# Mixer projections of a hybrid encoder: one signal per PSUM bank, copies bank by bank, and latent squares read from SBUF

**Profiler page.** The page is one execution under the profiler, slowest core; times in us unless marked ns, Lnnn a source line. Parts: engine busy times, 40 slices in busy tenths (PEclk is TensorE's granted clock), DMA queues, the critical chain, the costliest instruction groups (busy, mean ns, idle before and its releaser), DMA issues.

```text
span 2891.1 us, 45587 instructions
## 1 busy us (share of the span) xinstructions
PE 2829.2 (98%) x16937; PEld 2645.4 (92%) x16937; DVE 1615.3 (56%) x2157; ACT 984.3 (34%) x1930; POOL 1484.3 (51%) x1189
## 2 busy tenths in 40 slices
PE   8999999999999999999899999999999999999998
PEld 8999977789999999999799998776989999999997
DVE  7533345645765555655793334456467555655557
ACT  4222234532233333333342223354231333333334
POOL 2222233233378888887522222332424788888782
PEclk9999999999999999999999999899999999999999
DMA  5212210021212111211322212100212111111113
GB/s 170 50 38 37 32 39 1 1 97 44 97 30 59 44 58 44 58 44 44 110 90 55 32 31 39 32 1 1 104 60 75 45 53 49 47 54 44 47 55 135
DMA packets 208445, 154.77 MB, mean 54 GB/s; under 512 B 37736, under 2 KB 191992, under 8 KB 207552
## 3 DMA queue, kind: packets, MB, share of 16 engines
q1 hardware_dynamic: 191184, 111.16, 15.0%
q10 hardware_dynamic: 17136, 41.89, 3.8%
HBM read 128.43 MB, written 24.59 MB: 53 GB/s over the span
## 4 chain that ended last, share of the span: by engine, by line
PE 34%; issue 24%; POOLq 23%; POOL 13%; DVE 3%; ACT 2%; DVEq 1%; ACTq 0%; DMA 0%
PE acc L788 8%; PE acc L792 7%; PE acc L791 7%; POOL slab_lo L704 5%; POOLq L721 3%; POOLq L716 3%; POOLq L711 3%; POOL slab_raw L722 2%; POOLq L725 2%; POOLq L728 2%; POOLq L731 2%; POOLq L734 2%; POOL small_lo L704 2%; POOLq L667 1%; POOLq L670 1%
## 5 line engine op out<-in xcount | busy, mean ns | idle before, releaser
L704 POOL TENSOR_TENSOR slab_lo<-slab_raw,slab_hi 128x512 fp32r<-128x512 f32 (+1 forms) x376 | 414.2, 1110 | 98.8 <-ACT slab_hi L1977 63.2
L560 POOL TENSOR_TENSOR slab_hi<-slab_raw,ones 128x1024 fp32r<-128x1024 f32 x63 | 124.3, 1972 | 656.4 <-PE acc L788 458.7
L788 PE MATMUL acc<-act_hi,slab_hi 128*128 128x352 f32 x1296 | 427.9, 330 | 11.2 <-ACT residual L1694 8.7
L792 PE MATMUL acc<-act_lo,slab_hi 128*128 128x352 f32 x1296 | 417.3, 322 | 0.0
L791 PE MATMUL acc<-act_hi,slab_lo 128*128 128x352 f32 x1296 | 416.5, 321 | 0.0
L1977 ACT ACTIVATE slab_hi<-slab_raw 128x512 fp32r<-128x512 f32 (+1 forms) x372 | 193.4, 544 | 395.4 <-DMA slab_raw<-in_w_ffn_in 161.3
L1350 PE MATMUL acc<-act_hi,slab_hi 128*128 128x352 f32 x992 | 322.2, 325 | 0.9 <-ACT small_lo_f L2009 0.5
L1353 PE MATMUL acc<-act_hi,slab_lo 128*128 128x352 f32 x992 | 318.3, 321 | 0.0
L1354 PE MATMUL acc<-act_lo,slab_hi 128*128 128x352 f32 x992 | 318.0, 321 | 0.0
L2763 DVE TENSOR_TENSOR branch<-acc,branch 128x704 f32<-128x704 f32 x288 | 256.7, 891 | 88.4 <-PE acc L1418 74.0
L704 POOL TENSOR_TENSOR small_lo<-slab_raw,small_hi 128x256 fp32r<-128x256 f32 (+1 forms) x224 | 218.3, 978 | 113.8 <-ACT small_hi L1977 80.3
(11 more groups left out here) (514 smaller groups left out, 7301.4 us busy)
## 6 DMA issues: line engine op xcount, KB each, us to landing
slab_raw<-in_w_ffn_in SPq DMA_DIRECT2D x152, 256.0 KB, 3.0
slab_raw<-in_w_in SPq DMA_DIRECT2D x40, 512.0 KB, 4.7
slab_raw<-in_w_ffn_out SPq DMA_DIRECT2D x80, 256.0 KB, 2.6
x_spill<-residual ACTq DMA_DIRECT2D x2, 4224.0 KB, 11.5
residual<-x_spill ACTq DMA_DIRECT2D x2, 4224.0 KB, 12.7
f_spill<-residual ACTq DMA_DIRECT2D x2, 4224.0 KB, 12.4
slab_raw<-in_w_out SPq DMA_DIRECT2D x16, 512.0 KB, 4.3
slab_raw<-in_w_ffn_in SPq DMA_DIRECT2D x12, 512.0 KB, 3.8
```

Of the source, the lines that this page charges most:

```text
L560: pool.tensor_tensor(hi, raw, ONES[:, 0:1].broadcast_to([P, SLAB]), ALU.mult)
L704: pool.tensor_tensor(lo, QUAD[q][:, c0:c1], hi, ALU.subtract).then_inc(unit_ready, 1)
L788: mm = pe.matmul(out, wh, HH[:, x], start=k == 0, stop=False)
L792: mm = pe.matmul(out, wh, HL[:, x], start=False, stop=k == KT - 1)
```

**Timings so far.**

- time, median of 3: 2886.68 us (2886.48 to 2892.9)
- span of the profiled execution (its own time lies in the interval above): 2891.1 us
- granted TensorE clock, mean of the span: 0.991
- TensorE matmul busy: 2829.2 us (98%)
- TensorE weight load busy: 2645.4 us (92%)
- VectorE busy: 1615.3 us (56%)
- ScalarE busy: 984.3 us (34%)
- GpSimd busy: 1484.3 us (51%)

**Reference program.**

```python
def project_inputs(h, pos, w_in, b_gates, g_q_norm, w_uq, g_kv_norm):
    idx = [int(i) for i in np.cumsum(IN_SIZES)[:-1]]
    qm, km, vm, om, gates, cq, ckv, kr = jnp.split(h @ w_in, idx, axis=-1)
    qm = qm.reshape(B, S, M_HEADS, M_DK)
    km = km.reshape(B, S, M_HEADS, M_DK) * (M_DK ** -0.5)
...
    q = (rmsnorm(cq, g_q_norm) @ w_uq).reshape(B, S, A_HEADS, NOPE_DIM + ROPE_DIM)
...
    ckv = rmsnorm(ckv, g_kv_norm)

for l in range(DEPTH):
    h = rmsnorm(xp, g_pre_mix[l])
    qm, km, vm, om, ig, lf, qn, qr, ckv, kr = project_inputs(...)
    (C, n, m), hcell = mlstm_prompt(qm, km, vm, ig, lf)
    kn, v = expand_kv(ckv, w_ukv[l])
    attn = mla_prompt_attention(qn, qr, kn, kr, v)
    xp = residual_update(xp, mlstm_output(hcell, om, g_mlstm_head[l], xp.dtype), attn, ...)
```

**Change tried.** A new semaphore, fill_bank, is raised by the last matmul of bank 0 and by that of bank 1 in each tile of a fill; the last of bank 2 still raises tile_done. ScalarE waits for fill_bank before each of its first two copies and for tile_done before the third. The square of the first two latent tiles is moved behind the three copies and a drain, and reads the copied tile in SBUF. To make room, several semaphores that are raised one after the other are merged into one with higher counts (kr_full with new_taken, pt_first and pt_second with oc_hi, oc_lo with attn_out, m_stored with out_stored).

```diff
             def product_step(l, slot, slot_use, s, set_use, k, frees=(), banks=None, by_bank=False):
...
                     mm = pe.matmul(out, wh, HL[:, x], start=False, stop=k == KT - 1)
+                    if by_bank and k == KT - 1 and n < NG - 1:
+                        mm.then_inc(fill_bank, 1)
...
                         mm = product_step(l, i % 2, SLAB_PAIRS[i % 2] + 2 * p + i // 2, 0, SET_PAIRS + 4 * p + i, k,
-                                          frees=(1 - i % 2,) if i else (), banks=(l * PAIRS + p - 1) * 4 + i - 1 if i else None)
+                                          frees=(1 - i % 2,) if i else (), banks=(l * PAIRS + p - 1) * 4 + i - 1 if i else None, by_bank=True)
...
                 def fill(p, par, a, b):
                     for i in range(a // KT, b // KT):
-                        act.wait_ge(tile_done, l * TILES + TILE_PAIRS + 4 * p + i + 1)
+                        done = l * TILES + TILE_PAIRS + 4 * p + i + 1
                         if p == PAIRS:
                             dst, func, scale = X[:, i * T:(i + 1) * T], ACT.Copy, 1.0
-                            if i < 2:
-                                act.activation(by(LSQ[i], 3), pset(0), ACT.Square).then_inc(csq_ready, 1)
...
                         if p == 0:
+                            act.wait_ge(tile_done, done)
                             act.activation(by(dst[:, 0:T], 3), pset(0), func, scale=scale).then_inc(emptied[0], 1)
                         else:
                             for n in range(NG):
+                                if n < NG - 1:
+                                    act.wait_ge(fill_bank, 2 * ((l * PAIRS + p - 1) * 4 + i) + n + 1)
+                                else:
+                                    act.wait_ge(tile_done, done)
                                 e = act.activation(dst[:, n * TG:(n + 1) * TG], bank(n, TG), func, scale=scale)
                                 if n < NG - 1:
                                     e.then_inc(bank_emptied, 1)
                             e.then_inc(emptied[0], 1)
+                        if p == PAIRS and i < 2:
+                            act.drain()
+                            act.activation(LSQ[i][:, 0:T], dst, ACT.Square).then_inc(csq_ready, 1)
...
-                pe.wait_ge(new_taken, l + 1)
+                pe.wait_ge(kr_new, 2 * l + 2)
...
-                pe.wait_ge(oc_hi, l + 1)
-                pe.wait_ge(oc_lo, l + 1)
+                pe.wait_ge(pt_oc_hi, l * 3 + 3)
+                pe.wait_ge(oc_lo_out, 2 * l + 1)
```

More of the change, by code:

```diff
@@ L317, in encoder_step @@
         emptied = [sem("set_emptied0"), sem("set_emptied1")]
-        bank_emptied = sem("bank_emptied")
+        bank_emptied, fill_bank = sem("bank_emptied"), sem("fill_bank_done")
         x_spilled, x_back = sem("x_spilled"), sem("x_back")
@@ L332, in encoder_step @@
         gate_exps, gate_turned, gates_ready = sem("gate_exps"), sem("gate_turned"), sem("gates_ready_then_mixer_cleared")
-        m_stored = sem("m_stored")
+        m_stored = sem("m_then_out_stored")
         state_loaded, state_stored, states_ready = sem("state_loaded"), sem("state_stored"), sem("states_ready")
@@ L341, in encoder_step @@
         lat_scaled, lat_hi, lat_ready = sem("lat_scaled"), sem("lat_hi"), sem("lat_ready")
-        cache_turned, cache_taken, new_taken = sem("cache_turned"), sem("cache_taken"), sem("new_taken")
-        kr_mul, kr_turned, kr_full = sem("kr_mul_then_v_ones"), sem("kr_then_wuk_turned"), sem("kr_full")
+        cache_turned, cache_taken = sem("cache_turned"), sem("cache_taken")
+        kr_mul, kr_turned, kr_new = sem("kr_mul_then_v_ones"), sem("kr_then_wuk_turned"), sem("kr_full_then_new_rows_taken")
         krope_hi, rows_known_hi, rows_set = sem("krope_hi"), sem("constant_rows_hi"), sem("rows_set")
@@ L357, in encoder_step @@
         ss_scores, ss_max, ss_exp, ss_probs = sem("sample_scores"), sem("sample_max"), sem("sample_exp"), sem("sample_probs")
-        ss_turned, pt_first, pt_second = sem("sample_turned"), sem("sample_pt_first"), sem("sample_pt_second")
-        ss_mixed, oc_hi, oc_lo, ss_wide, attn_out = sem("sample_mixed"), sem("sample_oc_hi"), sem("sample_oc_lo"), sem("sample_wide"), sem("attn_out")
+        ss_turned, pt_oc_hi = sem("sample_turned"), sem("sample_pt_first_second_then_oc_hi")
+        ss_mixed, ss_wide, oc_lo_out = sem("sample_mixed"), sem("sample_wide"), sem("sample_oc_lo_then_attn_out")
         mix_hi, mix_ready = sem("mix_hi"), sem("mix_ready")
@@ L362, in encoder_step @@
         out_turned, rows_act, rows_dve = sem("c_done_then_out_turned"), sem("rows_act"), sem("c_out_then_rows_dve")
-        out_stored = sem("out_stored")
         q_free, unit_sum, unit_ready, unit_used, g_part = sem("q_free"), sem("unit_sum"), sem("unit_ready"), sem("unit_used"), sem("g_part")
@@ L541, in _ @@
                 if c < CH - 1:
-                    sp.dma_start(o["y_prompt"][0, c * P:(c + 1) * P, :], ROWS[:, c * D:(c + 1) * D]).then_inc(out_stored, 16)
+                    sp.dma_start(o["y_prompt"][0, c * P:(c + 1) * P, :], ROWS[:, c * D:(c + 1) * D]).then_inc(m_stored, 16)
                 else:
-                    sp.dma_start(o["y_sample"][0, :, :], W2[0:DEC, 0:D]).then_inc(out_stored, 16)
-            sp.wait_ge(out_stored, 16 * CH)
+                    sp.dma_start(o["y_sample"][0, :, :], W2[0:DEC, 0:D]).then_inc(m_stored, 16)
+            sp.wait_ge(m_stored, 32 * LAYERS + 16 * CH)
         @block.gpsimd
@@ L623, in _ @@
                 pool.wait_ge(lat_ready, l * 4 + 2)
-                pool.wait_ge(kr_full, l + 1)
+                pool.wait_ge(kr_new, 2 * l + 1)
                 wide = lambda t: t.rearrange("p (s h c) -> p s h c", s=2, h=HEADS)
@@ L675, in _ @@
                 pool.wait_ge(lat_ready, l * 4 + 4)
-                pool.wait_ge(new_taken, l + 1)
+                pool.wait_ge(kr_new, 2 * l + 2)
                 one32 = ONES[:, 0:1].unsqueeze(2).broadcast_to([P, 32, HD])
@@ L680, in _ @@
                 lo_parts(0)
-                pool.wait_ge(attn_out, l + 1)
+                pool.wait_ge(oc_lo_out, 2 * l + 2)
                 pool.wait_ge(nat_stored, (l + 1) * 64)
@@ L769, in wait_set, with product_step @@
                 pe.wait_ge(emptied[s], l * SET_USES[s] + use + 1)
-            def product_step(l, slot, slot_use, s, set_use, k, frees=(), banks=None):
+            def product_step(l, slot, slot_use, s, set_use, k, frees=(), banks=None, by_bank=False):
                 frees = list(frees)
@@ L1016, in _ @@
                 cache_half(0, 3)
-                pe.wait_ge(kr_full, l + 1)
+                pe.wait_ge(kr_new, 2 * l + 1)
                 cache_half(1, 5)
@@ L1171, in _ @@
                         max_blocks(0, j, j + 2, (6, 7))
-                pe.wait_ge(pt_first, l + 1)
+                pe.wait_ge(pt_oc_hi, l * 3 + 1)
                 q_head(1)
@@ L1178, in _ @@
                 mix_sample(0, 1)
-                pe.wait_ge(pt_second, l + 1)
+                pe.wait_ge(pt_oc_hi, l * 3 + 2)
                 mix_sample(1, 0)
@@ L1237, in _ @@
                                 if n == 1:
-                                    pe.wait_ge(attn_out, l + 1)
+                                    pe.wait_ge(oc_lo_out, 2 * l + 2)
                                     pe.wait_ge(krope_hi, l * 2 + 2)
@@ L1814, in _ @@
                 q_nope_part(0)
-                act.wait_ge(kr_full, l + 1)
+                act.wait_ge(kr_new, 2 * l + 1)
                 act.activation(KH[0][64:96], KRF[:, 0:SEQ], ACT.Copy).then_inc(krope_hi, 1)
@@ L1840, in _ @@
                 act.wait_ge(lat_ready, l * 4 + 4)
-                act.wait_ge(new_taken, l + 1)
+                act.wait_ge(kr_new, 2 * l + 2)
                 for kt in range(0, 8, 2):
@@ L1851, in _ @@
                         act.activation(PTT.rearrange("p (t c) -> p t c", t=8)[:, :, 0:P], by(PS[:, 0:SEQ], 8), ACT.Copy)
-                        act.activation(PT9[0:DEC, 0:P], bank(2, P, (0, DEC)), ACT.Copy).then_inc(pt_first, 1)
+                        act.activation(PT9[0:DEC, 0:P], bank(2, P, (0, DEC)), ACT.Copy).then_inc(pt_oc_hi, 1)
                     act.wait_ge(ss_max, l * 2 + e + 1)
@@ L1857, in _ @@
                 act.activation(PTT.rearrange("p (t c) -> p t c", t=8)[:, :, P:2 * P], by(PS[:, 3 * BANK:3 * BANK + SEQ], 8), ACT.Copy)
-                act.activation(PT9[0:DEC, P:2 * P], bank(5, P, (0, DEC)), ACT.Copy).then_inc(pt_second, 1)
+                act.activation(PT9[0:DEC, P:2 * P], bank(5, P, (0, DEC)), ACT.Copy).then_inc(pt_oc_hi, 1)
                 act.wait_ge(ss_mixed, (l + 1) * 2)
-                act.activation(OCH[:, :], bank(7, 512), ACT.Copy).then_inc(oc_hi, 1)
+                act.activation(OCH[:, :], bank(7, 512), ACT.Copy).then_inc(pt_oc_hi, 1)
                 def finish(h, e):
@@ L1886, in _ @@
                         if n == 1 and b == 3:
-                            act.wait_ge(attn_out, l + 1)
+                            act.wait_ge(oc_lo_out, 2 * l + 2)
```

(11 more changed lines are left out.)

**Forecast.** TensorE was taken to bound the stage, leaving its tile-boundary gaps: 6.4 us at eight, about 4.2 at four latent ones, perhaps 1 to 2 elsewhere. 2886.7 - 11 gave about 2875.5 us, between 2870 and 2883.

**Effect.** The edit saved 0.66% of the run time.

The changed kernel took 2871.38 us (median of 5, 2868.21 to 2873.01), the kernel before 2889.19 us (median of 5, 2886.48 to 2892.9). The ratio is 0.9934, with a 95% interval of 0.9922 to 0.9946: 16 to 23 us less. A later comparison, on another occasion and with more executions of before, gave medians of 2872.84 us (6 executions) against 2887.8 us (25), a ratio of 0.9948 (0.9936 to 0.9960): 15.0 us less, 11.6 to 18.5 by the interval.

A forecast was written before the change was run, and what follows sets the result against it.

The forecast's parts named there:

- TensorE is the bound and ScalarE only waits: In the mixers, TensorE was said to be busy 98% of the span, so only its gaps at tile boundaries could be won.
- A boundary without other work: Tile boundary with no other matmuls between: 0.80 us lost at each of eight, 6.4 us, expected to vanish.
- The square out of PSUM ahead of the copies: Four boundaries where the next pair is the latents: TensorE waits 0.89 us; 3.6 us, about 4.2 with lost issue slots.
- The twelve large gaps: Eight boundaries without other work and four latent ones: listed waits of 8.7 us, about 10.6 us by starts.
- The other twelve boundaries: Remaining tile boundaries in the mixers, which together with the last copy may give another 1 to 2 us.
- The way to the other side: 64 added signals each break the matmul stream, 5 us in all, and other waits swallow the gain: about 2892 us; slower 0.05.

**Why the prediction was right in direction and range, and a few us short.**

The main cause of the measured outcome: TensorE's matmul stream sets the time of the mixers, and the change closes the pauses that this stream made at each tile boundary while ScalarE emptied the PSUM banks. Matched matmul by matmul, the pauses in the two layers' mixers became 15.0 us shorter, and the kernel 15.0 us faster (ratio 0.9948, 0.9936 to 0.9960, against 25 executions of the kernel before).

- **TensorE is the bound and ScalarE only waits: right.** With both parts of the change taken out again, but its merged semaphores and raised signals kept, the kernel took 2888.52 us against 2887.8 us of before, a ratio of 1.0 (0.9991 to 1.001). Within that interval, some 3 us either way, the gain is in the gaps and nowhere else.
- **A boundary without other work loses 0.80 us, and a signal per bank closes it: right.** Matmuls across it started 0.96 us apart before and 0.16 us after, at all eight. The reason given, that bank 0 signals early enough for delay, copy and release to end before TensorE wants the bank, holds: 0.36 us until the copy, some 0.46 us for the copy and 0.15 us for the release make 0.97 us, and TensorE wants bank 0 again 1.13 us after the start of its last matmul in it. With ScalarE made to wait for the whole tile again, the eight gaps were back.
- **The square out of PSUM ahead of the copies costs 1.05 us at four boundaries: right.** With the squares alone put back, each of the four waited 0.9 us again and the kernel was 8.1 us faster than before (4.9 to 11.3; 10.7 us by the starts of the matmuls) instead of 15.0. With the squares moved and the per-bank waits taken out, it was 3.5 us faster (1.2 to 6.1; 3.8 by the starts). The moved square itself took 1.09 us from SBUF and nobody waited for it.
- **The size: short.** The forecast took 11 us off 2886.7 us and gave 2875.5 us as the time; the measured medians were 2871.38 and 2872.84 us, inside the range of 2870 to 2883. A little luck is in that: the kernel before had a median of 2887.8 us over 25 executions, and the base that was 1.1 us too low made up for a part of the gain that was 4 us too small. The twelve large gaps were sized rightly: 10.6 us forecast, 8 x 0.81 + 4 x 1.05 = 10.7 us measured. Two smaller terms were not. The other twelve boundaries, with four matmuls between, and the wait of the sum of latent squares for the last copy were put at "another 1 to 2 us" and then hardly counted; they gave 12 x 0.11 = 1.3 us and 2 x 0.66 = 1.3 us. And the second matmul behind a pause, which starts 0.24 instead of 0.16 us after the first, was seen only as a possible cost of the new signals; it was a cost of the old pauses, 0.08 us at 24 boundaries, 1.9 us. 10.7 + 2.6 + 1.9 makes 15.2 us, which is the 15.0 us but for rounding.
- **The way to the other side, that each of the 64 signals breaks the stream as a wait does, 0.08 us each and 5 us in all, did not come.** With the signals raised and not waited for, the matmuls behind them started 0.16 us later, as before, and the kernel was no slower (ratio 1.0). TensorE: Matmul & The Clock Gate, a page of the Trainium skill, says under "The cost: per-tile semaphore tail" that increments by the matmuls of concurrent tiles serialize, at 26.3 ns each; by that figure 64 signals would be an estimated 1.7 us. These traces, with full-size matmuls one after the other, show no such cost: the mixer of the first layer, which has 32 of the 64 signals, was 0.1 us shorter than before with the signals raised and both parts of the change taken out.
- **ScalarE reads one bank while TensorE writes the next ones: it slows neither by more than 1%.** During a copy out of bank 0 the matmuls into banks 1 and 2 kept their distance of 0.16 us, and a copy of one bank took 0.467 us in the median, 0.463 before. The page PSUM — Partial Sum Buffer of the Trainium skill advises this under "Summary: rules for kernel authors": read from a different bank than the one being written, and guard by bank. The trace agrees.
- **What of the first comparison was not the change.** The first two traces differ by 24.7 us in span, and the first two medians by 17.8. Behind the mixers TensorE's clock falls from 2.4 to 1.2 GHz for short spells, though the engine was busy 16.0 of the 16.1 us ahead of the first of them in the trace of before, and how many there are differs from one execution to the next: in the kernel with both parts of the change taken out again, which has all the old gaps, the clock there was 0.95 and 0.94 of the full one, in the kernel before 0.91 and 0.91. Why they come where they do stays open. The six executions of before with a mean clock of 0.993 took 2888.6 us in the median, the three of the changed kernel at that clock, in the later comparison, 2873.1: 15.5 us less. So nothing measured ties the 9.7 us between the first traces that are not gaps to the change; the two traces of the changed kernel alone differ by 4.9 us in span.

**What to carry to other kernels.**

Where a product reuses PSUM banks that another engine empties, a signal from the last matmul of each bank hides the copy behind the matmuls into the other banks, as long as signal, copy and release together (0.97 us here) take no longer than the matmuls that follow the bank's last one in the tile (1.13 us from its start to the next tile's first). Put the copy that frees the bank ahead of every other reader of the product, and let those read the copy. Size a pause by the distance of the starts across it and one matmul further, not by the idle time that the profile lists: behind these copies it listed 8.7 us in twelve places and 0.8 us in two more, and 15.0 us were there to be won.

**What the runs showed of the hardware that was not expected.**

A pause of the matmul stream costs 0.08 us beyond the pause: the first matmul behind it takes 0.40 us in place of 0.32, and the second starts 0.24 us after it instead of 0.16, at every one of the 24 boundaries. The weight loads of the kernel before show what goes with it. In the stream a load starts 0.16 us ahead of its own matmul; behind a wait it starts only 0.03 us ahead:

```profile
144.05 0.19 PEld L791 LDWEIGHTS acc<-act_hi,slab_lo 128*128 128x128 f32 x1
144.21 0.32 PE L791 MATMUL acc<-act_hi,slab_lo 128*128 128x352 f32 x1
...
145.30 0.19 PEld L788 LDWEIGHTS acc<-act_hi,slab_hi 128*128 128x128 f32 x1 [0.90 <-issue]
145.33 0.40 PE L788 MATMUL acc<-act_hi,slab_hi 128*128 128x352 f32 x1 [0.65 <-ACT residual L1694]
145.41 0.19 PEld L791 LDWEIGHTS acc<-act_hi,slab_lo 128*128 128x128 f32 x1
145.57 0.32 PE L791 MATMUL acc<-act_hi,slab_lo 128*128 128x352 f32 x1
```

A pause is not needed for it. At 313.33 us the projection follows shorter matmuls of the mixer (65 columns, 0.11 us apart) after 0.08 us, so without a pause. Its first weight load starts at 313.30, again 0.03 us ahead, and the second matmul starts 0.25 us after the first. That the late load is the reason was not tested by a run of its own.

The spread of the kernel's time goes mostly with TensorE's clock. Of 25 executions of the kernel before, the two with a mean granted clock of 0.991 took 2893.0 and 2893.9 us, the six at 0.995 had a median of 2885.2, and the one at 0.996 took 2881.8: a spread of 12 us, nearly the size of the whole gain.
